# Two GpSimd operations moved, an eighth convolution tap on TensorE, and an earlier copy out of two PSUM banks

## The edit

It has four parts.

- `PE_TAPS[3]` is 8 in place of 7: of each chunk of the fourth pair one more tap is a diagonal matmul, and one less is VectorE's. ScalarE writes two more diagonals.
- `OUT_TAP[1][1]` is 7 in place of 10: the second block of the third pair (slabs 10 and 11) is copied out three taps earlier in the second pair's taps.
- GpSimd makes the low part of slab 10 after the last three adds of the first pair instead of ahead of them.
- GpSimd waits for VectorE's layer-norm diagonals, makes the low part of the third `pw2` slab (slab 30), and scales the memory's keys after it; before, the scaling came first.

```diff
-PE_TAPS = (0, 0, 0, 7)
+PE_TAPS = (0, 0, 0, 8)
...
-OUT_TAP, U_TAP = ((7, 14), (3, 10), (6, 14)), ((17, 20), (8, 14), (10, 18))
+OUT_TAP, U_TAP = ((7, 14), (3, 7), (6, 14)), ((17, 20), (8, 14), (10, 18))
...
-            add_taps(0, {0: [6], 3: [7], 6: [8], 9: [9], 12: [10], 15: [11]})
+            add_taps(0, {0: [6], 3: [7], 6: [8], 9: [9], 15: [10, 11]})
...
             slab(Pos(pw2["slab"] + 1))
+            g.wait_ge(diag_v, 4)
+            slab(Pos(pw2["slab"] + 2))
             g.wait_ge(mrow_done, 1)
             keys = Pos(memkv["blk"])
             for c in range(4):
                 g.wait_ge(evac[keys.slot(4, c)], keys.turns(4, c) + 1)
             g.tensor_tensor(mk, mk, var[:, MEM:2 * MEM].unsqueeze(1).broadcast_to([P, 4, MEM]), ALU.mult).then_inc(keys_scaled, 1)
-            g.wait_ge(diag_v, 4)
-            slabs(pw2["slab"] + 2, gq["slab"] + AHEAD)
+            slabs(pw2["slab"] + 3, gq["slab"] + AHEAD)
```

## The computation

```python
def conformer_conv(hn, w_pw1, b_pw1, w_dw, b_dw, ln_g, ln_b, w_pw2, b_pw2):
    u = hn @ w_pw1 + b_pw1
    a, g = jnp.split(u, 2, axis=-1)
    u = a * jax.nn.sigmoid(g)
    u = depthwise_causal_conv(u, w_dw) + b_dw      # 31 taps, 1024 channels
    u = layernorm(u, ln_g, ln_b)
    u = jax.nn.silu(u)
    return u @ w_pw2 + b_pw2

mkv = rms_norm(mem, mem_norm_gain) @ w_mem_kv      # keys and values of the memory
```

## Where the time went without the edit

| | |
|---|---|
| median of three runs | 2123.0 us |
| the profiled execution, its own time | 2123.58 us |
| its span, first to last instruction | 2121.7 us |
| TensorE busy | 2095.8 us, 99% |
| VectorE busy | 1012.2 us, 48% |
| ScalarE busy | 806.8 us, 38% |
| GpSimd busy | 939.5 us, 44% |
| mean granted TensorE clock | 0.997 |

### Profiler output for the unedited kernel

How to read it: one execution, slowest core, us unless ns; L and a number is a source line. 1 busy time by engine, 2 the same in 40 slices (tenths; PEclk the granted TensorE clock), 3 DMA queues, 4 the chain that set the end, 5 groups by cost and what they waited for, 6 DMA issues and landing times.

```text
span 2121.7 us, 26514 instructions
## 1 busy us (share of the span) xinstructions
PE 2095.8 (99%) x9904; PEld 1702.2 (80%) x9904; DVE 1012.2 (48%) x1572; ACT 806.8 (38%) x1251; POOL 939.5 (44%) x437
## 2 busy tenths in 40 slices
PE   9999999999999999999999999999999999999998
PEld 7778888888888866888888887878867888888887
DVE  7997613122366465632132365572453456254462
ACT  7766322222343167322222354351254333232232
POOL 5986444444435411444444441544443444444442
PEclk9999999999999999999999999999999999999999
DMA  5332322222222222232222221322211222222221
GB/s 194 134 121 93 139 99 99 99 99 91 90 99 98 102 80 81 94 105 99 99 96 82 99 100 40 106 98 97 87 55 60 99 100 98 101 82 101 95 99 60
DMA packets 33802, 205.30 MB, mean 97 GB/s; under 512 B 4512, under 2 KB 6688, under 8 KB 10672
## 3 DMA queue, kind: packets, MB, share of 16 engines
q1 hardware_dynamic: 33424, 199.87, 26.8%
q10 hardware_dynamic: 288, 4.19, 0.5%
HBM read 197.73 MB, written 6.32 MB: 96 GB/s over the span
## 4 chain that ended last, share of the span: by engine, by line
PE 63%; issue 23%; POOL 10%; DVE 3%; ACT 1%; POOLq 0%; DMA 0%; DVEq 0%; ACTq 0%
PE gp L611 19%; PE gp L613 19%; PE gp L612 19%; POOL w_lo L500 9%; DVE ms L1584 1%; POOL pool_sum L523 1%; PE ms L783 1%; PE gp L660 0%; PE gp L659 0%; PE gp L658 0%; PE ms L810 0%; PE gp L967 0%; DVE a_lo L1584 0%; PE gp L907 0%; DMA raw<-w_hbm 0%
## 5 line engine op out<-in xcount | busy, mean ns | idle before, releaser
L500 POOL TENSOR_TENSOR w_lo<-raw,w_hi 128x1024 fp32r<-128x1024 f32 x350 | 849.3, 2429 | 1093.6 <-ACT w_hi L1093 1075.7
L611 PE MATMUL gp<-a_hi,w_hi 128*128 128x512 f32 (+1 forms) x1456 | 567.3, 390 | 2.4 <-DVE a_lo L1584 1.6
L613 PE MATMUL gp<-a_hi,w_lo 128*128 128x512 f32 (+1 forms) x1456 | 563.2, 387 | 0.0
L612 PE MATMUL gp<-a_lo,w_hi 128*128 128x512 f32 (+1 forms) x1456 | 563.1, 387 | 0.0
L1093 ACT ACTIVATE w_hi<-raw 128x1024 fp32r<-128x1024 f32 x349 | 365.5, 1051 | 506.2 <-PE gp L613 435.6
L612 PE MATMUL gp<-b_lo,w_hi 128*128 128x512 f32 (+1 forms) x1216 | 469.7, 386 | 0.0
L611 PE MATMUL gp<-b_hi,w_hi 128*128 128x512 f32 x1184 | 462.8, 391 | 0.0
L613 PE MATMUL gp<-b_hi,w_lo 128*128 128x512 f32 x1184 | 460.6, 389 | 0.0
L611 PEld LDWEIGHTS gp<-a_hi,w_hi 128*128 128x128 f32 x1456 | 273.4, 188 | 60.7 <-DVE a_lo L1584 1.8
L612 PEld LDWEIGHTS gp<-a_lo,w_hi 128*128 128x128 f32 x1456 | 273.4, 188 | 56.7 <-issue 1.4
L613 PEld LDWEIGHTS gp<-a_hi,w_lo 128*128 128x128 f32 x1456 | 273.4, 188 | 55.7
(11 more groups left out here) (337 smaller groups left out, 1828.2 us busy)
## 6 DMA issues: line engine op xcount, KB each, us to landing
raw<-w_hbm SPq DMA_DIRECT2D x176, 1024.0 KB, 4.8
proj_scratch<-kT ACTq DMA_DIRECT2D x2, 2048.0 KB, 6.5
fbias<-negc_scratch SPq DMA_DIRECT2D x16, 256.0 KB, 3.4
h<-x_hbm SPq DMA_DIRECT2D x4, 512.0 KB, 7.1
u_pad<-proj_scratch SPq DMA_DIRECT2D x1, 2048.0 KB, 9.7
big<-proj_scratch SPq DMA_DIRECT2D x1, 2048.0 KB, 8.7
out_hbm<-h SPq DMA_DIRECT2D x8, 256.0 KB, 2.2
mem_raw<-mem_hbm SPq DMA_DIRECT2D x1, 1024.0 KB, 12.2
```

The costliest lines, as they stand in the source:

```text
L500: g.tensor_tensor(at(w_lo), src, f32(at(w_hi)), ALU.subtract).then_inc(w_lo_done, 1)
L611: pe.matmul(o, wh, xh, start=start, stop=False)
L612: pe.matmul(o, wh, xl, start=False, stop=False)
L613: return pe.matmul(o, wl, xh, start=False, stop=stop)
```

## A guess before measuring

TensorE, busy 99% of the span, was taken as the bound, with VectorE and GpSimd nearly full. Terms 2.0 + 0.3 + 1.5 = 3.8 over 2123.58 made 2126.8 on the median; range 2122.1 to 2128.3.

## Timing with the edit

About level: a run takes 0.2% more time than it did.

The change takes 2127.57 us (median of 13 runs, 2125.32 to 2128.78), the kernel before 2122.87 (13 runs, 2122.75 to 2123.50). The ratio is 1.002, 95% interval 1.0013 to 1.0027: 4.7 us slower, between 2.8 and 5.7.

The account below looks back on a forecast made before the run.

Parts of the forecast that it names:

- Slab 10: Before slab 10: TensorE newly waits 1.25 for its low part, no clock fall; VectorE gains 0.64 at the first pair's add.
- the slower rival: The 1.25 wait before slab 10 lowers the clock; slabs 10 and 11 take 1.7 more; sum 5.5, 2128.5; chance 0.12.
- The copy sooner: First projection slab: wait at 83.41 goes; VectorE stands 1.65, TensorE waits 2.1 before slab 14, taps start at 119.6.
- the 4.0: TensorE's wait at 83.41 for VectorE's bank copy: 2.3 idle plus 1.7 from half clock behind it.
- The eighth tap: Diagonal taps: adds 1.7 on TensorE, 2.0 late at the memory's keys; VectorE's saving lost waiting 2.3 for GpSimd.
- The scaling: Layer norm: collision moves from diagonal to first low part, 0 gained; TensorE stands 3.5 before `pw2`, clock fall costs 1.5.
- the first rival: Layer norm: the first low part runs before the scaling, TensorE starts 1.9 earlier, clock stays; 2123.4, chance 0.15.
- The clock: Half-clock falls in TensorE's new idles: 0.3 for the wait before slab 14, 1.5 on the first `pw2` matmuls.
- The stretch at 0.50: Sign of being right: half clock just behind the first low part of `pw2`.
- the rival in which the clock stays up: No clock fall in the 3.5 idle before `pw2`: sum 2.3, 2125.3; chance 0.13.
- The step down to the median: Sum of 3.8 taken over the profiled execution's 2123.58, 0.58 above its runs' median; on the median 2126.8.
- Slower: Outcome above 2127.2: the slower rival, 0.12, plus the forecast with the fall at 96 in full, 0.15; chance 0.27.

Follow-up runs that it names:

- the version with the late scaling: The kernel before with only the scaling of the memory's keys moved behind slab 31's low part; median 2121.77 us, ratio 0.9993.

## Review

### Why the prediction was right, and where it was off

**Slab 10.** Right: the wait is 1.07 (1.25 forecast), VectorE gained 0.59 (0.64), and the clock did not fall behind it, here or in the other four profiles with this wait (1.03 to 1.09). So the slower rival is out as a mechanism, though four times of the change lie at its 2128.5: with twenty unread matmuls, which leave this wait as it is, none does.

**The copy sooner.** Right in each exchange: 1.55 before the gate's copy (1.65), 2.02 before slab 14 (2.1), taps at 119.62 (119.6), no wait left in the first projection slab. That `u` caps what the copy can bring is shown by the copy alone and by the version with the late scaling: both have taps from 118.5 to 118.6 with TensorE there before. For the same reason the 4.0 that the prediction read off for the wait at 83.41 is too much: the half clock behind it is worth 0.66, not 1.7.

**The eighth tap.** Right: the wait for GpSimd at the fourth pair's sum is 2.13 (2.3), and alone the tap costs 1.1 on the median and at the first `pw2` matmul (184.34 against 183.24). In the profile of before that matmul was 0.4 late for another reason, as told above; without it the tap costs 1.5.

**The scaling.** Right, and the margin on which the first rival hung was 0.40: the scaling began at 182.26, the low part at 182.66; it ended at 185.17, 0.55 after the scaling did. The first `pw2` matmul came at 185.43; 183.3 + 2.0 had been forecast. But the 0 that was taken for the move is too small. From the second chunk's first tap to that matmul it is 53.24 with the move and 52.62 with the scaling put back, so the move costs 0.6. The profile of before, from which the 0 was read, hid 0.43 of this, as its half clock held the matmul that long. The rule of the Trainium skill that the prediction cited (page "SBUF — State Buffer", section "Who interferes with whom") agrees: 2.51 beside the scaling, 0.69 without it.

**The clock is the term that was mis-sized.** Without any fall the sum was 2.0 over 2123.58, 2125.6; the profiled execution, which has none, took 2125.47. The forecast added 0.3 and 1.5 for falls. Judged by the times, a fall before `pw2` is worth about 2.0 in the change (the middle group, 2127.5, against 2125.5 with twenty unread matmuls; 1.95 in the profiled execution with slab 10 put back) and occurs in about 10 of 13 executions; one before slab 14 is worth 0.7 to 0.9 and occurs in some 5 of 11 of the kernel with twenty unread matmuls. The step that failed, though the forecast came near, is the sentence that no wait of 1.86 or more after the first matmul went without a fall. It was read from one execution. In the change's own profile 2.02 and 3.08 went without one, in the version with the late scaling 2.34, and before the spread 1.88 to 1.89 in four others. The stretch at 0.50 that the prediction named as a sign of being right is not in the change's profile. So the rival in which the clock stays up (2125.3, given 0.13) is what 3 of 13 executions did, and the forecast describes most of the others. The Trainium skill, page "TensorE: Matmul & The Clock Gate", section "What's actually happening", has it that the place where the clock first rises differs between runs; what these traces show of that is that the first 36 matmuls, the same in all kernels here, took 5.63 us in the profile of before and 6.65 in the version with the late scaling. On falls the runs decide: they come and go at the same waits. Where the prediction set the rule aside, it was right on the median and wrong on the single execution.

**The step down to the median.** The sum was read off an execution at 2123.58 and then put on the median, 0.58 lower. That 0.58 is about what the half clock behind 83.41 is worth (0.66), which that execution has and the version with the late scaling, the same up to there, has not. Against an execution without it the taps of the change are 1.0 late (119.62 against 118.60), not 0.34. On 2123.58 the forecast would have been 2127.4. This step and the size of the falls account for about the 0.8 that was missing.

**Chances.** "Slower" had 0.27. With a median 4.7 above before, and 4.2 as the bound, it deserved about as much as "same".

Left open: what decides, at the same idle, whether the clock falls. No experiment here varied that by itself.

### What to carry to other kernels

Where one engine is 99% busy and two others are nearly full, a wait taken away is worth only what lies between it and the next thing that is late. List those next things with their times before you count a gain; here 4.0 became 0.2, since with the copy sooner a bank came free only just before 94.63 and an operand was ready only at 118.50. An operation that collides with the critical chain has to be moved past the whole chain, not to its next link. And where idle ahead of work that counts can't be removed, fill it: ten more matmuls that nobody reads took 1.8 us off the change's median.

### What the runs showed of the hardware that was not expected

- The same wait is followed by half clock in one execution and not in another: 2.34 at 83.41 in the earlier trace rows, and 2.34 with 1.00 behind it in the version with the late scaling; about 2.0 before slab 14 with a fall (scaling behind slab 31) and without (the change). Idles of 1.88 to 1.89 before the spread went without one in four profiles. Behind idles of 1.70 or less (before slab 14, with slab 10 put back) no trace here shows one.
- A half-clock stretch can be 6.8 us long instead of 3.4: 182.81 to 189.63 in the scaling alone, begun inside the idle of 3.06.
- The length of TensorE's idle before work that counts shows in the spread of the times: kernels with 3.1 us there spread over 3.2 to 3.5 us, all others, with 1.3 or less there, over 0.3 to 1.5.
